# A retention loop on 8 cores: the tail of each chunk issued inside the next chunk

## The chip, the cores and the metric

The kernel runs on the 8 NeuronCores of one Trainium2 chip. Each core handles 2 of the 16 sequences of 2048 tokens with the same program, and no core waits for another. The metric is the device time of the slowest core in microseconds. Times from the profile are of one execution, on its slowest core, core 0.

## The reference

A decoder trunk of two layers. Layer 0 mixes tokens by multi-scale retention, chunk by chunk; layer 1 by a causal convolution. Both add a small cross-attention over 256 memory positions, gate the result and project it out.

```python
for i in range(DEPTH):                       # DEPTH = 2
    h = rmsnorm(x, norm_pre_g[i])
    if i % N_MIXERS == 0:
        branch, xq, gate = retention_branch(h @ ret_w_in[j], positions)
    else:
        branch, xq, gate = conv_branch(h @ conv_w_in[j], ...)
    xa = memory_attention(xq, mem_k, mem_v)
    y = jnp.concatenate([branch, xa], axis=-1) * jax.nn.silu(gate)
    x = x + rmsnorm(y @ w_out, norm_post_g[i])
```

The part that the change touches is the scan over chunks of 128 tokens, with 8 heads, 128 wide in q and k and 192 wide in v, the normalisation of each head's output, and the product with the gate:

```python
def step(state, qkv):
    qn, kn, vn = qkv
    scores = jnp.einsum('bihd,bjhd->bhij', qn, kn) * intra[None]
    inner = jnp.einsum('bhij,bjhv->bihv', scores, vn)
    cross = jnp.einsum('bihd,bhdv->bihv', qn, state) * xi[None, :, :, None]
    new_state = state * chunk_decay[None, :, None, None] + jnp.einsum(
        'bjhd,bjhv->bhdv', kn * zeta[None, :, :, None], vn)
    return new_state, inner + cross
...
o = ((o - mu) * lax.rsqrt(var + EPS)).reshape(b, s, BRANCH_WIDTH)
```

## The kernel before

A core works through its 2 sequences in groups of 512 tokens, 4 groups each, so 8 groups in all. For a group, layer0 and then layer1 run to the end before the next group starts. Weights come from HBM in blocks of 1 MB through three buffers (WS); the SyncE queue issues them.

In layer0 the group is normalised and transposed, then Q and K (rotated), V, the queries of the memory attention (xqT) and the gate (yT, feature-major, after silu) are projected. Then comes the retention loop over the 4 chunks of 128 tokens (line 678), then the load of the output weights Wo, mem_attn and out_proj.

The order on each engine is that in which the Python code issues the operations. Every operation names what it reads and writes; class Prog turns that into semaphore waits, and each engine's stream is run in the order of issue. Names of the form psN are PSUM banks, and an operation that reads a bank counts as writing it, so two users of a bank always follow each other. mm_group (line 494) issues most matmuls, all recorded under line 499.

One chunk c of the retention loop, with bi = c % 2 choosing the buffers:

- Head. PE transposes the 8 blocks of Q into bank 0 and the 8 of K into bank 1 (L687). DVE multiplies bank 0 by xi into qT (L692); ACT copies bank 1 into kT (L696).
- Two halves, hh = 0 and 1, of four heads each. PE computes four score blocks into bank 2 (L708), DVE multiplies them by the mask into ST (L712), PE computes the four outputs, from ST and V (L724) and from qT and the state (L725), into banks 3 and 4 (first half) or 5 and 6 (second). PE computes the state's increment in two pairs into bank 7 (L738), each followed by DVE's update of the state (L748); ACT copies the state to bf16 (L752). Then the statistics: DVE sums (L764), ACT squares and sums (L772), small DVE operations (L775 to L782), a power on POOL (L784), a last small DVE operation (L786). ACT normalises the four heads out of PSUM into ON (L797). All this is issued for half 0 before anything of half 1.
- Tail. PE transposes the 12 blocks of ON into banks 0 and 1, 8 and 4 of them (L809). ACT copies bank 0 and then bank 1 into ontT (L819), and DVE multiplies each part into the gate yT (L822).

After the loop mem_attn starts with scores into banks 0 and 1, which ACT turns into exponentials (L537); out_proj begins with a small POOL operation (fence, L399) that waits for the output weights.

Of the kernel before, what the change touches and what calls it, by code (L numbers as in the profile page):

```python
# [9 lines left out]
BF16 = mybir.dt.bfloat16  # L10
I32 = mybir.dt.int32
AF = mybir.ActivationFunctionType
# [10 lines left out]
NCH = 4  # L23
# [4 lines left out]
DBG_STAGE = 99  # L28
SKIP = set()
# [175 lines left out]
def build_program(nseq, seqlen, layers=(0, 1)):  # L205
# [32 lines left out]
    with ExitStack() as st:  # L238
        P = Prog(nc, st)
# [14 lines left out]
        def a32(off_bytes, shape):  # L254
            n = int(np.prod(shape))
            return arena32[:, off_bytes // 4: off_bytes // 4 + n]
# [8 lines left out]
        t1b = [a32(46 * KB + i * 2 * KB, [512]) for i in range(2)]  # L265
# [15 lines left out]
        ARENA_KEYS = []  # L281

        xqT = P.sb("xqT", [128, 4, T], BF16)
        yT = P.sb("yT", [128, 16, T], BF16)
        pT = [P.sb(f"pT{i}", [128, T], BF16) for i in range(2)]
        rinv = P.sb("rinv", [128, T], F32)
        ontT = P.sb("ontT", [128, 12, 128], BF16)
# [4 lines left out]
        ident = P.sb("ident", [128, 128], BF16)  # L292
# [23 lines left out]
        psum16 = psum.bitcast(BF16)  # L316

        def bank(i):
            return psum[:, i, :]

        def bank16(i):
            return psum16[:, i, :]
# [79 lines left out]
        for g in range(ng):  # L402
            ang, red, r = rtmp
            P.dve(lambda e, g=g: e.tensor_tensor(
                out=ang[:], in0=posf[:, g * NCH:(g + 1) * NCH].unsqueeze(2).broadcast_to([128, NCH, 64]),
                in1=invf[:].unsqueeze(1).broadcast_to([128, NCH, 64]), op=ALU.mult),
                reads=["posf", "invf"], writes=["rt0"])
            for which, shift in ((1, 0.0), (0, math.pi / 2)):
                def f_red(e, shift=shift):
# [6 lines left out]
                    out=red[:], in0=ang[:], scalar1=shift, scalar2=1.0 / TWO_PI, op0=ALU.add, op1=ALU.mult),  # L416
                    reads=["rt0"], writes=["rt1"])
                P.dve(lambda e: e.tensor_scalar(out=r[:], in0=red[:], scalar1=MAGIC, scalar2=None, op0=ALU.add),
                      reads=["rt1"], writes=["rt2"])
                P.dve(lambda e: e.tensor_scalar(out=red[:], in0=r[:], scalar1=-MAGIC, scalar2=-TWO_PI,  # L420
                                                op0=ALU.add, op1=ALU.mult),
                      reads=["rt2"], writes=["rt1"])
                P.dve(lambda e, shift=shift: e.scalar_tensor_tensor(
                    out=r[:], in0=ang[:], scalar=shift, in1=red[:], op0=ALU.add, op1=ALU.add),
                    reads=["rt0", "rt1"], writes=["rt2"])
                P.dve(lambda e: e.tensor_scalar(out=red[:], in0=r[:], scalar1=3.14159, scalar2=-3.14159,
                                                op0=ALU.min, op1=ALU.max),
                      reads=["rt2"], writes=["rt1"])
                P.act(lambda e, which=which: e.activation(out=rope[:, which], in_=red[:], func=AF.Sin),
                      reads=["rt1"], writes=[f"rope{which}"])  # L430
            P.act(lambda e: e.mul(out=rope[:, 2], in_=rope[:, 1], mul=-1.0), reads=["rope1"], writes=["rope2"])
            P.dma("sp", "ropest", lambda e, g=g: e.dma_start(
                out=rope_s[:, :, g * NCH:(g + 1) * NCH, :].rearrange("w p c d -> p w c d"), in_=rope[:]),
                reads=["rope0", "rope1", "rope2"], writes=[f"rope_s{g}"])
# [176 lines left out]
        def layer0(gi, gs, tok0):  # L611
# [8 lines left out]
            for blk in range(4):  # L620
# [4 lines left out]
                for c in range(NCH):  # L625
                    bk = IPB[(blk * NCH + c) % len(IPB)]
# [8 lines left out]
                        out=t14, in0=p4, in1=cosb[:, c, :].unsqueeze(1).unsqueeze(1).broadcast_to([128, 4, 2, 64]),  # L635
                        op=ALU.mult), reads=[f"ps{bk}", "rope"] + ARENA_KEYS, writes=[f"t1_{c % 2}"])

                    def frot(e, c=c, p4=p4, t24=t24):
# [6 lines left out]
                        out=dst[:, c, col0:col0 + 512], in0=t1, in1=t2, op=ALU.add),  # L645
                        reads=[f"t1_{c % 2}", f"t2_{c % 2}"] + ARENA_KEYS, writes=[f"{dkey}{c}"])
# [3 lines left out]
            for vb in range(3):  # L650
                w, wk = w_next()
                for c in range(NCH):
                    bk = IPB[(vb * NCH + c) % len(IPB)]
# [21 lines left out]
            if gs == 0:  # L675
                P.dve(lambda e: e.memset(state[:], 0.0), writes=["state0", "state1"])
                P.pool(lambda e: e.memset(state_bf[:], 0.0), writes=["stbf0", "stbf1"])
            for c in (range(NCH) if DBG_STAGE > 5.5 or DBG_STAGE < 4.9 else ([1, 2, 3] if DBG_STAGE == 5.4 else range(int(round((DBG_STAGE - 5.0) * 10)) + 1))):
                bi = c % 2
                for (src, skey, dstT, dkey, bk, scaled) in ((Qb, "Q", qT[bi], f"qT{bi}", 0, True),  # L680
                                                            (Kb, "K", kT[bi], f"kT{bi}", 1, False)):
# [9 lines left out]
                    if scaled:  # L691
                        P.dve(lambda e, pb=pb, dstT=dstT: e.tensor_tensor(  # L692
                            out=dstT, in0=pb.rearrange("p (h t) -> p h t", h=NH), in1=xi[:], op=ALU.mult),
                            reads=[f"ps{bk}", "xi"] + ARENA_KEYS, writes=[dkey])
                    else:
                        P.act(lambda e, pb=pb, dstT=dstT: e.activation(  # L696
                            out=dstT, in_=pb.rearrange("p (h t) -> p h t", h=NH), func=AF.Copy),
                            reads=[f"ps{bk}"] + ARENA_KEYS, writes=[dkey])
                if DBG_STAGE < 4.1:
                    continue  # L700
                for hh in range(2):
                    hs = list(range(4 * hh, 4 * hh + 4))
                    ST = STb[2 * bi + hh]
                    skey = f"ST{2 * bi + hh}"
                    def fs(e, hs=hs, bi=bi):
# [7 lines left out]
                        out=ST, in0=bank(2).rearrange("p (h t) -> p h t", h=4), in1=mask[:, 4 * hh:4 * hh + 4, :],  # L713
# [17 lines left out]
                    if not last_chunk:  # L731
                        for pp in range(2):
# [10 lines left out]
                            def fst(e, hs=hs, pp=pp):  # L743
                                ins = None
                                for n in (2 * pp, 2 * pp + 1):
# [7 lines left out]
                                                           in_=state[:, 4 * hh:4 * hh + 4, :], func=AF.Copy),  # L753
                              reads=[f"state{hh}"], writes=[f"stbf{hh}"])
                    if DBG_STAGE < 4.4 or "stats" in SKIP:
# [9 lines left out]
                        out=sm.rearrange("p (b h) -> p b h", b=2), in_=o4, axis=AX.X, op=ALU.add),  # L765
                        reads=okeys, writes=[ksm])

                    def fsq(e, sq=sq, ob=ob):
                        ins = None
                        for n in range(4):  # L770
# [7 lines left out]
                          reads=[kmu], writes=[knm])  # L778
                    P.dve(lambda e, sq=sq, nm=nm, rs=rs: e.scalar_tensor_tensor(
                        out=rs, in0=sq, scalar=1.0 / DV, in1=nm, op0=ALU.mult, op1=ALU.subtract),  # L780
                        reads=[ksq, knm], writes=[krs])
                    P.dve(lambda e, rs=rs: e.tensor_scalar(out=rs, in0=rs, scalar1=EPS, scalar2=None, op0=ALU.add),  # L782
                          reads=[krs], writes=[krs])
# [3 lines left out]
                        out=nm, in0=mu, scalar=-1.0, in1=rs, op0=ALU.mult, op1=ALU.mult),  # L787
                        reads=[kmu, krs], writes=[knm])
                    if DBG_STAGE < 4.5 or "fap" in SKIP:
                        continue  # L790
                    ON = ONb[bi]
# [6 lines left out]
                                               scale=rs[:, n:n + 1], bias=nm[:, n:n + 1])  # L798
                        return ins
                    P.act(fap, reads=okeys + [krs, knm] + ARENA_KEYS, writes=[f"ON{bi}_{hh}"])  # L800
                if DBG_STAGE < 4.6 or "tr2" in SKIP:
                    continue
                ON = ONb[bi]
                pbig = psum16[:, 0:2, :].rearrange("p a b -> p (a b)")

                def ftr2(e, ON=ON):
                    ins = None
                    for m in range(12):
                        ins = e.transpose(out=pbig[:, m * 128:(m + 1) * 128], in_=ON[:, m * 128:(m + 1) * 128],  # L809
                                          identity=ident[:])  # L810
                    return ins
                P.pe(ftr2, reads=[f"ON{bi}_0", f"ON{bi}_1", "ident"] + ARENA_KEYS, writes=["ps0", "ps1"])
                if DBG_STAGE < 4.7 or "gate" in SKIP:
                    continue
                ontb = t1b[bi].bitcast(BF16) if False else None
                for (m0, m1, bk) in ((0, 8, 0), (8, 12, 1)):
                    nm_ = m1 - m0
                    tmpb = ontT[:, m0:m1, :]
                    P.act(lambda e, bk=bk, nm_=nm_, tmpb=tmpb: e.activation(  # L819
                        out=tmpb, in_=bank16(bk)[:, 0:nm_ * 128].rearrange("p (m t) -> p m t", m=nm_), func=AF.Copy),  # L820
                        reads=[f"ps{bk}"], writes=[f"ontT{bk}"])
                    P.dve(lambda e, c=c, m0=m0, m1=m1, tmpb=tmpb: e.tensor_tensor(  # L822
                        out=yT[:, m0:m1, c * 128:(c + 1) * 128], in0=tmpb,
                        in1=yT[:, m0:m1, c * 128:(c + 1) * 128], op=ALU.mult),
                        reads=[f"ontT{bk}"] + [f"yT{m}" for m in range(m0, m1)],
                        writes=[f"yT{m}" for m in range(m0, m1)])
            if "pad" in SKIP:
                for i in range(60):
                    if "padscale" in SKIP:
                        P.act(lambda e: e.activation(out=xtmp[:, 0:16], in_=rinv[:, 0:16], func=AF.Copy, scale=zs[:, 0:1]),  # L830
                              reads=["rinv", "zs"], writes=["xtmp"])
                    elif "padbias" in SKIP:
                        P.act(lambda e: e.activation(out=xtmp[:, 0:16], in_=rinv[:, 0:16], func=AF.Identity, bias=zs[:, 0:1]),
                              reads=["rinv", "zs"], writes=["xtmp"])
                    else:
                        P.act(lambda e: e.activation(out=xtmp[:, 0:16], in_=rinv[:, 0:16], func=AF.Copy),
                              reads=["rinv"], writes=["xtmp"])
# [113 lines left out]
        for s in range(nseq):  # L951
            mem_kv(s)
            for gs in range(ngs):
                gi = s * ngs + gs
                tok0 = s * seqlen + gs * T
                for c in range(NCH):
                    P.dma("sp", f"xl{c}", lambda e, c=c, tok0=tok0: e.dma_start(
                        out=X[:, c, :], in_=x_d[tok0 + c * 128: tok0 + (c + 1) * 128, :]), writes=[f"X{c}"])
                P.dma("sp", "ropeld", lambda e, gi=gi: e.dma_start(
                    out=rope[:], in_=rope_s[:, :, gi * NCH:(gi + 1) * NCH, :].rearrange("w p c d -> p w c d")),  # L960
                    reads=[f"rope_s{gi}"], writes=["rope", "rope0", "rope1", "rope2"])
                if 0 in layers:
                    layer0(gi, gs, tok0)
                if 1 in layers:
                    layer1(gi, gs, tok0)
# [55 lines left out]
```

How the kernel before makes its waits and increments, by code:

```python
                def body(eng, stream=stream, fin=fin):  # L164
                    for waits, fn, inc in stream:
                        for s, v in waits.items():
                            eng.wait_ge(sems[s], v)
                        ins = fn(eng)
                        if inc is not None:
                            if isinstance(ins, (list, tuple)):
                                for x in ins:
                                    x.then_inc(sems[inc[0]], inc[1])
                            else:
                                ins.then_inc(sems[inc[0]], inc[1])
                    if fin:
                        for s, v in fin.items():
                            eng.wait_ge(sems[s], v)
```

## Time and profile before

| | us |
|---|---|
| median of two runs | 5132.24 |
| the two runs | 5124.04, 5140.44 |
| the profiled execution, its own time | 5163.29 |
| its span on the slowest core | 5161.7 |
| its shortest span on a core | 4992.9 |
| busy on the slowest core: PE | 3226.9 (63%) |
| PE's weight loads | 1446.8 (28%) |
| ACT | 1748.4 (34%) |
| DVE | 1671.8 (32%) |
| POOL | 315.1 (6%) |

The span runs from the first to the last instruction of a core. Busy times are sums over the whole span and average over stages with different limits. PE is the matmul engine, PEld its weight loads, ACT is ScalarE, DVE VectorE, POOL GpSimd. A line number names the line of the kernel that issued an instruction. In the chain of waits each piece of time is put down to the instruction that the following work waited for.

### The profile page before, as it was taken

How to read it: one execution, taken by the hardware profiler on the slowest of the kernel's cores; microseconds unless marked ns; L12 is line 12 of the kernel's file. 1: busy time of each engine (PE TensorE's matmuls, PEld its weight loads, DVE VectorE, ACT ScalarE, POOL GpSimd, SP SyncE). 2: the span in 40 equal slices, each digit the busy share in tenths (PEclk: the TensorE clock that was granted, in tenths of full speed). 3: DMA queues.
4: the chain of work that ended last, by engine and by line, in shares of the span. 5: the costliest groups of instructions: out<-in, count | busy, mean ns of one | idle time of the engine just before them, and what ended most of it. 6: DMA issues, size and time to landing. Idle time of an engine off the chain costs nothing.

```text
span 5161.7 us, 44244 instructions; the slowest of 8 cores (4992.9 to 5161.7 us)
## 1 busy us (share of the span) xinstructions
PE 3226.9 (63%) x13806; PEld 1446.8 (28%) x14048; DVE 1671.8 (32%) x3779; ACT 1748.4 (34%) x4184; POOL 315.1 (6%) x350
## 2 busy tenths in 40 slices
PE   0074856568483864659567596565948479483884
PEld 0032322323132322323123232232313233132331
DVE  1134234232434235231332313523243232434224
ACT  0033352424333352333513335142442324333252
POOL 1010001000010001100011000100001000010000
PEclk9986987679695997758767578677968578695786
DMA  9992202112030202202022020221202101030101
GB/s 140 141 178 53 90 6 97 65 49 74 33 134 33 90 1 85 82 33 90 23 78 90 33 90 1 93 74 49 74 33 102 60 38 57 33 128 39 66 1 49
DMA packets 84518, 346.15 MB, mean 67 GB/s; under 512 B 6848, under 2 KB 47040, under 8 KB 56000
## 3 DMA queue, kind: packets, MB, share of 16 engines
q1 hardware_dynamic: 49744, 308.64, 16.9%
q0 software_dynamic: 34544, 34.67, 6.4%
q8 instruction: 117, 1.92, 0.2%
q14 instruction: 113, 0.93, 0.1%
HBM read 358.04 MB, written 54.53 MB: 80 GB/s over the span
## 4 chain that ended last, share of the span: by engine, by line
PE 53%; ACT 19%; DVE 14%; issue 9%; DMA 3%; POOL 2%; DVEq 0%; ACTq 0%; SPq 0%; another core or an unknown queue 0%; POOLq 0%
PE psum L499 38%; ACT arena L888 8%; PE psum L903 7%; DVE rinv L542 4%; ACT junk L772 2%; DVE state L748 2%; DMA WS<-win_s 2%; ACT arena L942 1%; DMA X<-x 1%; DVE arena L940 1%; ACT arena L906 1%; POOL small L784 1%; DVE arena L938 1%; ACT arena L797 1%; PE psum L687 1%
## 5 line engine op out<-in xcount | busy, mean ns | idle before, releaser
L499 PE MATMUL psum<-hT,WS 128*128 128x512 bf16 (+1 forms) x4080 | 993.9, 408 | 42.6 <-DMA WS<-win_s 22.3
L499 PEld LDWEIGHTS psum<-hT,WS 128*128 128x128 bf16 x4160 | 429.9, 104 | 603.0 <-issue 329.7
L499 PE MATMUL psum<-arena,yT 128*128 128x512 bf16 x2008 | 509.7, 419 | 87.6 <-DVE yT L545 84.9
L878 DVE TENSOR_SCALAR arena<-identf,dw 128x128 bf16<-128x128 f32 x1536 | 309.8, 282 | 776.0 <-PE psum L895 775.7
L903 PE MATMUL psum<-gluT,arena 128*128 128x512 bf16 x1408 | 358.4, 408 | 158.5 <-ACT arena L888 156.7
L888 ACT ACTIVATE arena<-ident,dw 128x128 bf16<-128x128 bf16 x1440 | 429.6, 389 | 0.0
L499 PE MATMUL psum<-WS,hT 128*128 128x512 bf16 x1782 | 418.6, 397 | 3.8 <-issue 1.8
L499 PE MATMUL psum<-pT,memv 128*128 128x512 bf16 x128 | 63.7, 600 | 556.7 <-ACT pT L537 380.6
L895 PE MATMUL psum<-gluT,arena 128*128 128x512 bf16 x1504 | 377.9, 404 | 2.3
L499 PEld LDWEIGHTS psum<-arena,yT 128*128 128x128 bf16 x2048 | 214.9, 106 | 388.4 <-issue 253.1
L571 ACT ACTIVATE junk<-psum 128x512 bf16<-128x512 f32 x128 | 76.4, 597 | 598.7 <-PE psum L499 598.7
L542 DVE RECIPROCAL rinv<-psum 128x512 f32<-128x512 f32 x64 | 214.9, 3358 | 132.5 <-PE psum L499 132.5
L499 PEld LDWEIGHTS psum<-WS,hT 128*128 128x128 bf16 x1824 | 185.4, 102 | 234.4 <-issue 68.5
L604 ACT ACTIVATE yT<-psum 128x512 bf16<-128x512 f32 x256 | 151.9, 597 | 287.9 <-PE psum L499 286.6
L903 PEld LDWEIGHTS psum<-gluT,arena 128*128 128x128 bf16 x1440 | 140.9, 102 | 375.8 <-issue 295.9
L895 PEld LDWEIGHTS psum<-gluT,arena 128*128 128x128 bf16 x1536 | 156.6, 102 | 207.5 <-issue 105.5
L664 ACT ACTIVATE arena<-psum,zs 128x192 bf16<-128x192 f32 (+2 forms) x320 | 99.8, 387 | 335.4 <-PE psum L499 335.4
L485 PE MATMUL psum<-ident,hb 128*128 128x128 bf16 x512 | 64.8, 306 | 232.6 <-ACT hb L477 221.5
L724 PE MATMUL psum<-arena 128*128 128x192 bf16 x256 | 78.4, 343 | 205.4 <-DVE arena L712 205.4
L906 ACT ACTIVATE arena<-psum,dwb 128x512 f32<-128x512 f32 x96 | 66.0, 687 | 396.0 <-PE psum L903 396.0
L692 DVE TENSOR_TENSOR arena<-psum,xi 128x1024 bf16<-128x1024 bf16 x32 | 39.2, 1224 | 457.5 <-PE psum L687 454.5
L809 PE MATMUL psum<-ident,arena 128*128 128x128 bf16 x384 | 46.0, 308 | 225.3 <-ACT arena L797 225.3
(114 smaller groups left out, 3254.6 us busy)
## 6 DMA issues: line engine op xcount, KB each, us to landing
WS<-win_s SPq DMA_DIRECT2D x184, 1024.0 KB, 5.1
arena<-wout_s SPq DMA_DIRECT2D x32, 2048.0 KB, 8.2
X<-x SPq DMA_DIRECT2D x32, 512.0 KB, 6.2
out<-X SPq DMA_DIRECT2D x32, 512.0 KB, 2.6
win_s<-ret_w_in POOLq DMA_DIRECT2D x12, 1024.0 KB, 107.2
win_s<-conv_w_in POOLq DMA_DIRECT2D x11, 1024.0 KB, 175.0
WS<-wkv_s SPq DMA_DIRECT2D x4, 1024.0 KB, 8.2
wout_s<-ret_w_out POOLq DMA_DIRECT2D x2, 2048.0 KB, 166.0
```

The costliest lines, as they stand in the source:

```text
L499: ins = e.matmul(out_ap, lhsT=l, rhs=r, start=(i == 0), stop=(i == n - 1))
L542: P.dve(lambda e: e.reciprocal(out=rinv[:], in_=bank(3)), reads=["ps3"], writes=["rinv"])
L604: P.act(lambda e, mc=mc, bk=bk: e.activation(out=yT[:, mc, :], in_=bank(bk), func=AF.Silu), reads=[f"ps{bk}"], writes=[f"yT{mc}"])
L664: ins = e.activation(out=Vb[:, c, lo:hi], in_=bank(bk)[:, lo - 512 * vb: hi - 512 * vb], func=AF.Copy, scale=zs[:, h:h + 1])
L724: e.matmul(o, lhsT=ST[:, n, :], rhs=Vb[:, c, h * DV:(h + 1) * DV], start=True, stop=False)
L748: ins = e.scalar_tensor_tensor(out=state[:, h, :], in0=state[:, h, :], scalar=cdec[h], in1=o, op0=ALU.mult, op1=ALU.add)
L772: ins = e.activation(out=junk[:, n * DV:(n + 1) * DV], in_=o, func=AF.Square, accum_out=sq[:, n:n + 1])
L878: ins = e.tensor_scalar(out=diagA[:, j, :], in0=identf[:], scalar1=dw[:, cb, j:j + 1], scalar2=None, op0=ALU.mult)
L888: ins = e.activation(out=diagB[:, j, :], in_=ident[:], func=AF.Copy, scale=dw[:, cb, 16 + j:17 + j])
L895: ins = e.matmul(bank(bk), lhsT=diagA[:, j, :], rhs=gluT[:, cb, j:j + T], start=(j == 0), stop=False)
L903: ins = e.matmul(bank(bk), lhsT=diagB[:, j, :], rhs=gluT[:, cb, k:k + T], start=False, stop=(j == 14))
L906: P.act(lambda e, cb=cb, bk=bk: e.activation(out=convT[:, cb, :], in_=bank(bk), func=AF.Identity, bias=dwb[:, cb:cb + 1]), reads=[f"ps{bk} ...
```

## The change

The loop body is cut into three functions, head(c), halves(c, list of halves) and tail(c), which issue what the three parts above issued. Their order is new: chunk 0 is issued as head and both halves; then for c = 1, 2, 3 come head(c), half 0 of c, the tail of c - 1, half 1 of c; the tail of chunk 3 is last.

The tail itself is changed as well. It works in two passes of 6 blocks each, where it had 8 and 4, and both passes use bank 2, where it had banks 0 and 1: PE transposes 6 blocks, ACT copies them out, DVE multiplies them into the gate, and then the same again.

The diff without the debugging switches that it removes, with the head and the halves left out where only their indentation or loop header changes:

```diff
-            for c in (range(NCH) if ... ):
+            def head(c):
                 bi = c % 2
...
-                for hh in range(2):
+            def halves(c, hh_list):
+                bi = c % 2
+                for hh in hh_list:
...
+            def tail(c):
+                bi = c % 2
                 ON = ONb[bi]
-                pbig = psum16[:, 0:2, :].rearrange("p a b -> p (a b)")
-
-                def ftr2(e, ON=ON):
-                    ins = None
-                    for m in range(12):
-                        ins = e.transpose(out=pbig[:, m * 128:(m + 1) * 128], in_=ON[:, m * 128:(m + 1) * 128],
-                                          identity=ident[:])
-                    return ins
-                P.pe(ftr2, reads=[f"ON{bi}_0", f"ON{bi}_1", "ident"] + ARENA_KEYS, writes=["ps0", "ps1"])
-                for (m0, m1, bk) in ((0, 8, 0), (8, 12, 1)):
-                    nm_ = m1 - m0
+                for p_ in range(2):
+                    m0, m1 = 6 * p_, 6 * p_ + 6
+
+                    def ftr2(e, ON=ON, m0=m0, m1=m1):
+                        ins = None
+                        for m in range(m0, m1):
+                            ins = e.transpose(out=bank16(2)[:, (m - m0) * 128:(m - m0 + 1) * 128],
+                                              in_=ON[:, m * 128:(m + 1) * 128], identity=ident[:])
+                        return ins
+                    P.pe(ftr2, reads=[f"ON{bi}_0", f"ON{bi}_1", "ident"], writes=["ps2"])
                     tmpb = ontT[:, m0:m1, :]
-                    P.act(lambda e, bk=bk, nm_=nm_, tmpb=tmpb: e.activation(
-                        out=tmpb, in_=bank16(bk)[:, 0:nm_ * 128].rearrange("p (m t) -> p m t", m=nm_), func=AF.Copy),
-                        reads=[f"ps{bk}"], writes=[f"ontT{bk}"])
+                    P.act(lambda e, tmpb=tmpb: e.activation(
+                        out=tmpb, in_=bank16(2)[:, 0:6 * 128].rearrange("p (m t) -> p m t", m=6), func=AF.Copy),
+                        reads=["ps2"], writes=[f"ontT{p_}"])
                     P.dve(lambda e, c=c, m0=m0, m1=m1, tmpb=tmpb: e.tensor_tensor(
                         out=yT[:, m0:m1, c * 128:(c + 1) * 128], in0=tmpb,
                         in1=yT[:, m0:m1, c * 128:(c + 1) * 128], op=ALU.mult),
-                        reads=[f"ontT{bk}"] + [f"yT{m}" for m in range(m0, m1)],
+                        reads=[f"ontT{p_}"] + [f"yT{m}" for m in range(m0, m1)],
                         writes=[f"yT{m}" for m in range(m0, m1)])
+
+            head(0)
+            halves(0, [0, 1])
+            for c in range(1, NCH):
+                head(c)
+                halves(c, [0])
+                tail(c - 1)
+                halves(c, [1])
+            tail(NCH - 1)
```

## Rows read from the trace of the kernel before

**Rows 1.** Spans and mean granted clock of the cores
```profile
core 0: 5161.7 us, clock 0.761
...
die 0 (median of its cores): 5157.3 us, clock 0.766
die 1 (median of its cores): 4999.0 us, clock 0.802
```

**Rows 2.** Busy time by stage, core 0: projections, retention loop
```profile
core 0: us, PE busy (x) PEld busy (x) DVE busy (x) ACT busy (x) POOL busy (x), PEclk, DMA share, GB/s
2044.00:2128.00 84.00, 83.41 (x379) 37.98 (x386) 24.88 (x50) 25.00 (x60) 20.32 (x16) 0.99 0.39 138
2128.00:2234.00 106.00, 34.53 (x243) 25.88 (x242) 37.55 (x100) 42.11 (x118) 8.07 (x8) 0.52 0.11 39
```

**Rows 3.** Groups by line and shape, whole span: busy us, mean ns | idle before
```profile
L819 ACT ACTIVATE ontT<-psum 128x1024 bf16<-128x1024 bf16 x32 | 32.7, 1023 | 53.7 <-PE psum L809 53.7
L819 ACT ACTIVATE ontT<-psum 128x512 bf16<-128x512 bf16 x32 | 19.0, 592 | 0.0
L692 DVE TENSOR_TENSOR arena<-psum,xi 128x1024 bf16<-128x1024 bf16 x32 | 39.2, 1224 | 457.5 <-PE psum L687 454.5
L822 DVE TENSOR_TENSOR yT<-ontT,yT 128x1024 bf16<-128x1024 bf16 x32 | 22.1, 692 | 148.1 <-ACT ontT L819 148.1
L822 DVE TENSOR_TENSOR yT<-ontT,yT 128x512 bf16<-128x512 bf16 x32 | 13.4, 418 | 0.0
```

**Rows 4.** Chain of waits over one chunk: start us, us, what
```profile
2150.90 1.45 PE psum L809 x12
...
2166.39 0.70 DVE arena L712
...
2175.24 0.17 DVE small L786
...
2175.50 1.73 ACT arena L797 x4
2177.23 0.14 issue
2177.36 1.45 PE psum L809 x12
...
2178.90 1.03 ACT ontT L819
...
2180.07 1.88 PE psum L687 x16
2182.03 1.03 ACT arena L696
2183.06 0.14 issue
2183.20 0.60 PE psum L708 x4
```

**Rows 5.** All instructions in order of time, middle and end of that chunk
```profile
2161.17 0.63 PE L708 MATMUL psum<-arena 128*128 128x128 bf16 x4
...
2166.28 0.16 DVE L786 SCALAR_TENSOR_TENSOR small<-small 128x4 f32<-128x4 f32 x1 [1.25 <-POOL small L784]
...
2166.54 1.72 ACT L797 ACTIVATE arena<-psum,small 128x192 bf16<-128x192 f32 x4 [2.12 <-DVE small L786]
...
2167.23 0.32 PE L724 MATMUL psum<-arena 128*128 128x192 bf16 x1 [5.42 <-DVE arena L712]
...
2177.36 1.44 PE L809 MATMUL psum<-ident,arena 128*128 128x128 bf16 x12 [7.02 <-ACT arena L797]
```

**Rows 6.** The same view at the loop's start, just behind the projections
```profile
2128.14 1.06 PE L687 MATMUL psum<-ident,arena 128*128 128x128 bf16 x16
```

**Rows 7.** The same view from the last tail to the memory attention
```profile
2228.70 1.72 ACT L797 ACTIVATE arena<-psum,small 128x192 bf16<-128x192 f32 x4 [2.12 <-DVE small L786]
...
2233.75 0.59 PE L499 MATMUL psum<-xqT,memkT 128*128 128x512 bf16 x1 [1.75 <-ACT ontT L819]
2233.93 1.28 ACT L537 ACT_TABLE_LOAD   x1 [0.32 <-remote]
2235.23 1.09 ACT L537 ACTIVATE pT<-psum 128x512 bf16<-128x512 f32 x2
...
2237.83 0.10 POOL L399 MEMSET fdummy<- 128x1 f32 x1 [9.49 <-DMA arena<-wout_s]
```

**Rows 8.** Chain of waits at the start of the output projection
```profile
2263.12 8.96 PE psum L499 x26
```

**Rows 9.** Chain of waits: a full stretch at either speed
```profile
2056.27 10.74 PE psum L499 x49
...
2272.18 13.04 PE psum L499 x49
```

**Rows 10.** Chain of waits, the last of the slow stretches
```profile
4900.82 13.04 PE psum L499 x49
```

More of the change, by code:

```diff
@@ L677, in layer0 @@
                 P.pool(lambda e: e.memset(state_bf[:], 0.0), writes=["stbf0", "stbf1"])
-            for c in (range(NCH) if DBG_STAGE > 5.5 or DBG_STAGE < 4.9 else ([1, 2, 3] if DBG_STAGE == 5.4 else range(int(round((DBG_STAGE - 5.0) * 10)) + 1))):
+            def head(c):
                 bi = c % 2
@@ L698, in layer0 @@
                             reads=[f"ps{bk}"] + ARENA_KEYS, writes=[dkey])
-                if DBG_STAGE < 4.1:
-                    continue
-                for hh in range(2):
+            def halves(c, hh_list):
+                bi = c % 2
+                for hh in hh_list:
                     hs = list(range(4 * hh, 4 * hh + 4))
@@ L800, in layer0 @@
                     P.act(fap, reads=okeys + [krs, knm] + ARENA_KEYS, writes=[f"ON{bi}_{hh}"])
-                if DBG_STAGE < 4.6 or "tr2" in SKIP:
-                    continue
+            def tail(c):
+                bi = c % 2
                 ON = ONb[bi]
-                pbig = psum16[:, 0:2, :].rearrange("p a b -> p (a b)")
-                def ftr2(e, ON=ON):
-                    ins = None
-                    for m in range(12):
-                        ins = e.transpose(out=pbig[:, m * 128:(m + 1) * 128], in_=ON[:, m * 128:(m + 1) * 128],
-                                          identity=ident[:])
-                    return ins
-                P.pe(ftr2, reads=[f"ON{bi}_0", f"ON{bi}_1", "ident"] + ARENA_KEYS, writes=["ps0", "ps1"])
-                if DBG_STAGE < 4.7 or "gate" in SKIP:
-                    continue
-                ontb = t1b[bi].bitcast(BF16) if False else None
-                for (m0, m1, bk) in ((0, 8, 0), (8, 12, 1)):
-                    nm_ = m1 - m0
+                for p_ in range(2):
[7 more added lines that the diff above has]
+                    P.pe(ftr2, reads=[f"ON{bi}_0", f"ON{bi}_1", "ident"], writes=["ps2"])
                     tmpb = ontT[:, m0:m1, :]
-                    P.act(lambda e, bk=bk, nm_=nm_, tmpb=tmpb: e.activation(
-                        out=tmpb, in_=bank16(bk)[:, 0:nm_ * 128].rearrange("p (m t) -> p m t", m=nm_), func=AF.Copy),
-                        reads=[f"ps{bk}"], writes=[f"ontT{bk}"])
+                    P.act(lambda e, tmpb=tmpb: e.activation(
+                        out=tmpb, in_=bank16(2)[:, 0:6 * 128].rearrange("p (m t) -> p m t", m=6), func=AF.Copy),
+                        reads=["ps2"], writes=[f"ontT{p_}"])
                     P.dve(lambda e, c=c, m0=m0, m1=m1, tmpb=tmpb: e.tensor_tensor(
```

## The prediction

> **What bounds the kernel now.** I read first the spans and granted clocks of the cores. The slowest core of the profiled execution took 5161.7 us, and that execution's own time is 5163.3 us, 1.6 more for what lies around the span. The two runs shown as before took 5124.0 and 5140.4 us, median 5132.2, so the profile is 31 us above the median. The reader should see in [rows 1] that this spread has a visible partner: cores 0 to 3 were granted a clock of 0.77 and took 5157 us, cores 4 to 7 were granted 0.80 and took 4999 us. All sums below are differences, so I add them to the span of one execution and carry the difference over to the median.
>
> Then the busy time by stage. In [rows 2] the projections ahead of the retention loop keep PE busy for 83.4 of 84 us, while in the 106 us of one group's four chunks no engine is busy even half of the time (ACT 42.1 us, DVE 37.6, PE 34.5). The loop is bound by a chain of waits that hops between engines, and that chain alone decides what the change is worth. There are 8 such groups, 32 chunks, and the two wide copies of L819 appear 32 times each [rows 3].
>
> Then the chain of waits in one chunk and its seam to the next [rows 4]. One chunk lasts 26.46 us (L809 at 2150.90 and at 2177.36). Two places matter. I measure both from the small DVE instruction of L786, which ends the statistics of a half.
>
> The seam: from L786 at 2175.24, ACT normalises the second half (L797, 1.73 us), PE transposes the 12 blocks (L809), ACT copies the first 8 out (L819, 1.03), PE transposes Q and K of the next chunk (L687, 1.88), ACT copies kT out (L696, 1.03), and at 2183.20 the next scores start (L708): 7.96 us.
>
> The middle: from L786 of the first half at 2166.28, DVE goes on at once with the mask of the second half at 2166.39 and PE starts that half's outputs (L724) at 2167.23: 0.95 us. The scores that this mask needs had been ready for 4.6 us [rows 5]: L708 of the second half ran at 2161.17. ACT's normalisation of the first half (2166.54) lies beside this path, not on it.
>
> **The change, part by part.** *The seam becomes shorter.* The tail no longer stands between L797 and the head. PE's transposes of Q and K of the next chunk follow the last state matmuls directly; their banks were emptied long before, so they run in PE's idle time while the statistics are worked out (PE sat idle 7.02 us ahead of L809 [rows 5]). DVE's multiplication into qT (1.22 us by [rows 3]) starts after L786 and ends 1.4 us after it, beside ACT. What is left is 0.26 us from L786 to L797, 1.73 for L797, 1.03 for the copy of kT, and 0.14 of hand-over to PE, the issue time before L708 in [rows 4]: 3.16 us. The gain is 7.96 - 3.16 = 4.80 us, at three seams of a group.
>
> *The middle becomes longer.* The tail of the chunk before is issued after the whole first half, L797 included, and before the second half. So ACT's first tail copy is queued behind L797 of the first half, whatever PE has ready. Both groups of 6 blocks use bank 2, and so do the scores of the second half: the second group waits for the first copy, the scores wait for the second. On DVE both gate multiplications stand ahead of the mask. PE's queue is held too: nothing behind the second group of transposes can pass it, outputs and state update of the second half included.
>
> The new path from L786 of the first half: 0.26 to L797, 1.73 for L797 (1.99); first copy of 6 blocks 0.81 (2.80); hand-over to PE 0.14 (2.94); 6 transposes 0.80 (3.74); hand-over to ACT 0.09 (3.83); second copy 0.81 (4.64); 0.14 (4.78); four score matmuls 0.60 (5.38); 0.09 (5.47); mask 0.70 (6.17); 0.14 (6.31); then L724. It was 0.95, so the loss is 5.36 us. The second gate multiplication (0.56) ends at 4.64 + 0.09 + 0.56 = 5.29, just before the mask could start at 5.47, and costs nothing. Chunk 0 has no tail in its middle, so a group pays this three times.
>
> Prices not seen: a copy of 768 bf16 elements out of PSUM. The rows show 592 ns for 512 and 1023 for 1024 [rows 3]; I take the middle, 0.81 us, and keep 0.59 and 1.02 as ends. The gate multiplication likewise lies between 418 and 692 ns: 0.56. Six transposes: 16 take 1.88 us and 12 take 1.45 in the loop [rows 4], 0.107 more for each, so 1.45 - 0.65 = 0.80. Just after the dense stage 16 took 1.06 [rows 6], so the low end is 6/16 of that, 0.40. PE is at a granted 0.52 over the loop [rows 2], which is the 1.2 GHz level nearly throughout, so I stay at 0.80.
>
> *The last tail.* Before, L797 ended at 2230.43 and the first exponential of the memory attention started at 2235.23, 4.80 us later [rows 7]. After: 0.14 + 0.80 + 0.09 + 0.81 + 0.14 + 0.80 + 0.09 + 0.81 = 3.68, then the table load of 1.28 and its hand-over: 5.0. The first attention scores need banks 0 and 1, now free early, and are ready 3.4 us after L797. The loss is 0.2 us a group.
>
> *Rest.* The number of instructions of every kind stays the same. No DMA is moved; the loads of Wo wait for the last readers of Q, K, V and qT as before, and the fence behind them ended at 2237.83, 25 us ahead of the first output projection at 2263, which hides some microseconds of shift either way [rows 7, 8].
>
> **The sum.** For a group: -3 x 4.80 + 3 x 5.36 + 0.2 = -14.40 + 16.08 + 0.2 = +1.9 us. Eight groups: +15 us. The profiled span would be 5177, its own time 5178, the median 5132.2 + 15 = 5147 us. In other words, a chunk in steady state goes from 26.46 to about 27.0 us. Unknown prices: both copies at their ends move the 24 middles by 24 x 0.43 = 10 us and the 8 last tails by 3.5; transposes at the fast level take off 24 x 0.40 + 8 x 0.80 = 16. The mechanism alone thus gives -15 to +29 us, 5117 to 5161. The runs shown differ by 8 us from their median each way.
>
> **The rivals.** *The tail is hidden (faster).* PE sat idle 5.42 us ahead of L724 in the middle [rows 5], and ACT 2.12 ahead of L797. If the tail ran there, only the seam would change: 8 x (-14.40 + 0.2) = -114 us, 5018 us. It speaks for it that all the tail's data are ready by then. It speaks against it that every row of ACT follows the order of its program, and L797 stands ahead of the tail copy; also two copies with six transposes between them need 2.65 us where ACT has 2.12. Chance 0.07. The Trainium skill ("Perfetto Trace Analysis", Optimization Strategy) says that interleaving regimes with different bottlenecks may improve a kernel; that advice would lead one to this rival. The Trainium skill ("TensorE: Matmul & The Clock Gate", on the 32x32 sub-arrays and queue depths) also says that ACT and DVE are strictly first in, first out; by that rule the time is that of my sum, and the trace agrees: DVE kept the mask 4.6 us behind finished scores.
>
> *The seam does not shrink (slower).* If something else held the next head, a late bank or qT, the middle's loss would stand alone: 8 x (16.08 + 0.2) = +130 us, 5262 us. It decides as soon as less than 1.1 of the 4.80 us is gained at a seam: 24 x 3.7 us plus 15 is the 2%. Against it: banks 0 and 1 have no other reader left, and qT is ready 1.7 us ahead of kT. Chance 0.04.
>
> *The granted clock moves.* In the dense stages 49 matmuls take 10.74 us or 13.04 us [rows 9]; on core 0 the chain has 62 full stretches of the one and 32 between 2272 and 4901 us of the other [rows 10]. The change shifts the cores by a microsecond or two per group and adds no PE work, so I expect no trend. Each stretch that changes level costs or returns 2.30 us; with +15 from the sum it takes 38 more slow ones to reach +2%: 5235 us. If all went back, as on cores 4 to 7, the time would be near 4999 + 16 = 5015 us. Chance 0.04 slower and 0.05 faster.
>
> **How the numbers follow.** My forecast has 0.80: 5147 us, with its own range 5109 to 5169 (5117 - 8 and 5161 + 8). The range reaches further toward what half a move of the clock to either side would do: 5095 to 5180, the upper end being the profiled execution's own time plus 15. Left outside are the hidden tail, the unshortened seam and a full move of the clock, 0.2 together. Two per cent, 103 us, is about what a measurement of this kernel can tell from no change. Faster by that: 0.07 and a little of the clock, 0.08. Slower: 0.06. Within: 0.86.
>
> **What would show it.** Right: L708 of the next chunk starts 3.2 us after L786 of the second half; L724 of the second half starts 6.3 us after L786 of the first; ACT's first tail copy sits right behind L797; L687 runs while the statistics are made; a chunk repeats every 27.0 us. Wrong: a tail copy ahead of L797, a copy of 768 outside 0.59 to 1.02 us, or a kT copy that waits for PE.

## The result: 0.2% slower, as the two terms nearly cancel

| | before | changed |
|---|---|---|
| median | 5127.75 us (21 runs) | 5143.78 us (24 runs) |
| ratio, 95% interval | | 1.0021 (1.0011 to 1.0031) |
| profiled execution, its own time | 5163.3 us | 5144.7 us |
| its span on the slowest core | 5161.7 us | 5143.1 us |

The ratio stands for +10.8 us, 5.6 to 15.9 by its interval. A second measurement of the changed kernel, beside the variants below, gave 1.0030 (1.0006 to 1.0054), and the kernel before against itself gave 0.9977 (0.9956 to 0.9999), so a few tenths of a per cent is where this measurement ends, and the ratio alone doesn't show a change of 0.2%. In some executions a die is granted a lower clock for part of the time and the run is some per cent longer; ratios with an interval leave those out, and where a variant has no such ratio I compare the spans of the cores with the highest clock.

That comparison also shows why the profiled span fell while the kernel became slower. The spans and granted clocks of the cores, changed kernel:

```profile
core 0: 5011.3 us, clock 0.803
core 1: 5128.5 us, clock 0.779
core 2: 5010.1 us, clock 0.804
core 3: 5143.1 us, clock 0.783
core 4: 5009.7 us, clock 0.801
core 5: 5019.3 us, clock 0.799
```

Cores at 0.80 took 5010 to 5025 us (cores 6 and 7 are the upper of these, median of the six 5015), where such cores took 4999 before [rows 1]: +16 us. On the occasion of experiment 7, in the executions that its ratios count, such cores have a median of 5014 us with the change and 4998 without it: +16 again. Cores 1 and 3 are 113 and 128 us behind for a reason of their own, told at the end.

The chain of waits at a seam and through the middle of the next chunk, core 3 (start us, us, what):

```profile
2204.34 0.17 DVE small L786
...
2206.32 0.92 ACT arena L696
2207.25 0.14 issue
2207.38 0.60 PE psum L708 x4
...
2216.93 0.18 DVE small L786
...
2218.92 0.71 ACT ontT L815
2219.63 0.14 issue
2219.76 0.81 PE psum L810 x6
...
2220.66 0.82 ACT ontT L815
2221.48 0.14 issue
2221.62 0.60 PE psum L708 x4
...
2222.31 0.70 DVE arena L712
...
2223.15 0.32 PE psum L724
```

The first two groups of lines answer to the seam in [rows 4]. From L786 at 2204.34 to the next scores at 2207.38 it is 3.04 us, where it was 7.96. L809 and L687 have left the chain: the transposes of Q and K ran at 2199.22, beside the statistics. The rest answers to the middle in [rows 5]: from L786 at 2216.93 to L724 at 2223.15 it is 6.22 us, where it was 0.95. The tail (L810, L815) now sits there, in a chain of its own: copy, transposes, copy, scores, mask.

All instructions in order of time at the same place show the queueing (in brackets the idle time before, and what ended it):

```profile
2211.82 0.84 PE L810 MATMUL psum<-ident,arena 128*128 128x128 bf16 x6
...
2217.19 1.73 ACT L797 ACTIVATE arena<-psum,small 128x192 bf16<-128x192 f32 x4 [2.12 <-DVE small L786]
2218.80 0.82 ACT L815 ACTIVATE ontT<-psum 128x768 bf16<-128x768 bf16 x1
2219.72 0.56 DVE L818 TENSOR_TENSOR yT<-ontT,yT 128x768 bf16<-128x768 bf16 x1 [2.63 <-ACT ontT L815]
2219.76 0.80 PE L810 MATMUL psum<-ident,arena 128*128 128x128 bf16 x6 [7.11 <-ACT ontT L815]
```

PE had finished the first six transposes at 2212.66, and ACT came to them at 2218.80, 6.1 us later, directly behind L797. ACT had been idle for 2.12 us of that. PE sat idle for 7.11 us, until that copy had emptied bank 2.

### The profile page after: what moved, and what is told of

Same layout as the page of the kernel before. It is cut to its first block, busy times and chain, and to the rows that moved or that the text cites. A ratio compares the mean times of both kernels' runs of the same rounds, so it can differ in the third digit from the quotient of the medians.

```text
span 5143.1 us, 44486 instructions; the slowest of 8 cores (5009.7 to 5143.1 us)
## 1 busy us (share of the span) xinstructions
PE 3165.3 (62%) x14048; PEld 1432.9 (28%) x14048; DVE 1674.9 (33%) x3779; ACT 1752.5 (34%) x4184; POOL 315.5 (6%) x350
## 4 chain that ended last, share of the span: by engine, by line
PE 52%; ACT 20%; DVE 14%; issue 9%; DMA 3%; POOL 2%; DVEq 0%; ACTq 0%; SPq 0%; POOLq 0%
PE psum L499 37%; PE psum L908 9%; ACT arena L893 8%; DVE rinv L542 4%; ACT junk L772 2%; DMA WS<-win_s 2%; ACT arena L797 2%; DVE state L748 2%; DMA X<-x 1%; ACT arena L947 1%; DVE arena L945 1%; ACT arena L911 1%; POOL small L784 1%; DVE arena L943 1%; PE psum L738 1%
## 5 line engine op out<-in xcount | busy, mean ns | idle before, releaser
L499 PE MATMUL psum<-hT,WS 128*128 128x512 bf16 (+1 forms) x4160 | 924.7, 386 | 47.0 <-DMA WS<-win_s 32.2
L499 PEld LDWEIGHTS psum<-hT,WS 128*128 128x128 bf16 x4160 | 412.8, 100 | 555.7 <-issue 89.6
L908 PE MATMUL psum<-gluT,arena 128*128 128x512 bf16 x1440 | 437.9, 471 | 189.4 <-ACT arena L893 189.4
L499 PE MATMUL psum<-arena,yT 128*128 128x512 bf16 x2048 | 481.9, 401 | 84.9 <-DVE yT L545 84.9
L499 PE MATMUL psum<-WS,hT 128*128 128x512 bf16 x1824 | 406.5, 386 | 0.0
L900 PE MATMUL psum<-gluT,arena 128*128 128x512 bf16 x1536 | 347.7, 378 | 0.0
L908 PEld LDWEIGHTS psum<-gluT,arena 128*128 128x128 bf16 x1440 | 161.1, 116 | 465.1 <-issue 381.7
L900 PEld LDWEIGHTS psum<-gluT,arena 128*128 128x128 bf16 x1536 | 148.9, 97 | 184.3 <-issue 1.9
L810 PE MATMUL psum<-ident,arena 128*128 128x128 bf16 x384 | 52.2, 308 | 236.0 <-ACT ontT L815 179.6
L692 DVE TENSOR_TENSOR arena<-psum,xi 128x1024 bf16<-128x1024 bf16 x32 | 39.2, 1225 | 430.2 <-PE psum L687 429.9
```

The lines of the kernel that those rows point to most:

```text
L499: ins = e.matmul(out_ap, lhsT=l, rhs=r, start=(i == 0), stop=(i == n - 1))
L900: ins = e.matmul(bank(bk), lhsT=diagA[:, j, :], rhs=gluT[:, cb, j:j + T], start=(j == 0), stop=False)
L908: ins = e.matmul(bank(bk), lhsT=diagB[:, j, :], rhs=gluT[:, cb, k:k + T], start=False, stop=(j == 14))
```

## The experiments

Each variant starts from the changed kernel, but for the kernel before in 7; 9 puts 6 and 8 together. Each ratio and each "less than before" is against the kernel before. "Undisturbed cores" are those at the highest granted clock in the variant's profile; the kernel before has 4999 us there, and 4997 when measured beside the variants.

**1. The tail in banks of its own.** The main line of the difference to the changed kernel (the addresses of the transposes and ACT's copies follow it into banks 0 and 1):

```diff
-                    P.pe(ftr2, reads=[f"ON{bi}_0", f"ON{bi}_1", "ident"], writes=["ps2"])
+                    P.pe(ftr2, reads=[f"ON{bi}_0", f"ON{bi}_1", "ident"], writes=[f"ps{p_}"])
```

> The changed kernel, but the two passes of the tail use banks 0 and 1 instead of sharing bank 2 with the scores. Theory of the queues (the middle is lost because ACT's tail copies stand behind L797 and DVE's gate multiplications stand ahead of the mask): the scores of the second half no longer wait, the second copy follows the first directly, but the mask still waits for the second gate multiplication. L724 of the second half then starts 4.9 us after L786 of the first (6.2 in the changed kernel, 0.95 before). Against the kernel before: 24 x (3.9 - 4.85) for middles and seams and 8 x (-0.8) for the last tail, about -30 us, ratio 0.994. Rival, the shared bank is the whole cost: L724 goes back to about 1 us after L786 and the time falls by 24 x 4.85, ratio 0.977.

Measured: median 5093.8 us beside 5122.4, which is 0.994; six undisturbed cores took 4948 to 4964 us, about 40 less than before, where 30 were expected. The same place in its trace, core 5:

```profile
2181.32 0.16 DVE L786 SCALAR_TENSOR_TENSOR small<-small 128x4 f32<-128x4 f32 x1 [1.25 <-POOL small L784]
2181.57 1.73 ACT L797 ACTIVATE arena<-psum,small 128x192 bf16<-128x192 f32 x4 [2.12 <-DVE small L786]
2183.18 1.52 ACT L815 ACTIVATE ontT<-psum 128x768 bf16<-128x768 bf16 x2
2184.10 1.26 DVE L818 TENSOR_TENSOR yT<-ontT,yT 128x768 bf16<-128x768 bf16 x2 [2.62 <-ACT ontT L815]
2185.28 0.68 DVE L712 TENSOR_TENSOR arena<-psum,mask 128x512 bf16<-128x512 f32 x1
2186.11 0.32 PE L724 MATMUL psum<-arena 128*128 128x192 bf16 x1 [8.00 <-DVE arena L712]
```

The scores were ready at 2178, and still the mask came at 2185.28, right behind the gate multiplications in DVE's queue. L724 starts 4.79 us after L786, 4.9 expected. So sharing bank 2 was 1.4 of the 5.3 us, and 3.8 stay with a bank of its own; the trace puts them down to the order of issue on ACT and DVE, and experiment 5 takes them away by that order. The kernel was measured again on another occasion:

> The changed kernel with its tail in banks 0 and 1 once more, for an interval. Theory of the queues: ratio 0.994. The shared bank as the whole cost: 0.977.

Its median was 5151 beside 5121 us, with six runs spread from 5078 to 5223; it gives no verdict, but its undisturbed cores repeat the reading, 4956 to 4969 us, about 36 less than before.

**2. The new tail in the old order.**

```diff
-            head(0)
-            halves(0, [0, 1])
-            for c in range(1, NCH):
-                head(c)
-                halves(c, [0])
-                tail(c - 1)
-                halves(c, [1])
-            tail(NCH - 1)
+            for c in range(NCH):
+                head(c)
+                halves(c, [0, 1])
+                tail(c)
```

> The new tail alone (two passes of 6 blocks through bank 2), in the old order head, half 0, half 1, tail. Theory: banks 0 and 1 are free, so the next head's transposes follow the second pass; from L786 to the next scores 7.9 us as before, only the last tail loses 0.2 us a group. Ratio 1.000 (0 to +3 us). Rival, the 6+6 split or the shared bank is what made the changed kernel slower: ratio 1.002 or more and a longer seam.

Measured: ratio 0.9997 (0.9984 to 1.0010). From L786 to the next scores it is 7.86 us (2188.25 to 2196.11) beside 7.96. The next scores use bank 2 here too, but the last copy has emptied it at 2193.93, 2.2 us before they start. So the new form of the tail costs nothing in the old place; the shared bank costs its 1.4 us only in the new one.

**3. The seam alone.** The call `tail(c - 1)` is left out.

> The changed kernel without the tails of chunks 0, 1 and 2 of each group (their outputs are not transposed and not multiplied into the gate, so this work is left out); only the last chunk's tail is done. It shows the seam alone. Theory: L786 to the next L708 3.0 us, the middle 0.95 us as before; 24 x -4.85 + 8 x 0.2 = -115 us, ratio 0.978. Rival, the granted clock or something outside the loop takes back what the loop gives: ratio above 0.985 though the loop is 14.5 us shorter in each group.

Measured: six undisturbed cores took 4875 to 4888 us, 115 less than the 4997 before, as worked out. In its trace a seam takes 3.04 us (2149.47 to 2152.51) and the middle behind it 0.95 (2162.06 to 2163.01). The median, 5046 us beside 5122, is of four runs from 4994 to 5099 and gives no verdict. The seam's gain is real and reaches the end of the kernel; on these cores it was worth 2.3%, and the changed kernel gave all of it back in the middle.

**4. The same three functions, another place for the call.**

```diff
                 head(c)
-                halves(c, [0])
                 tail(c - 1)
-                halves(c, [1])
+                halves(c, [0, 1])
```

with the tail in banks 5 and 6, which are free there.

> All work done. The tail of the chunk before is called between the next chunk's head and its first half, and uses banks 5 and 6. Theory: L797, then ACT's copy of kT, then both tail copies; PE's 12 transposes stand ahead of the scores and DVE's two gate multiplications ahead of the first mask, which starts about 1.35 us later than without a tail. The middle is 0.95 us again. 24 x (-4.85 + 1.35) - 8 x 0.8 = -90 us, ratio 0.982. Rival, wherever the whole tail is put its full chain of 4 us is paid: ratio 0.995 or more.

Measured: ratio 0.9828 (0.9810 to 0.9847), six undisturbed cores near 4904 us, 93 less than before. In its trace L692 and L696 come directly behind the statistics and the tail fills the time around the first scores; the first mask waits for the gate multiplications, and nothing in the middle waits. The arithmetic is that of the changed kernel: the line on which `tail` is called, and the banks that it uses, decided between +0.2% and -1.7%. Experiment 1, with banks of its own in the middle, stands at -0.6%, so the larger part goes with the call.

**5. The tail cut into a moving part and a gating part.** Transposes and copies are issued behind ACT's squares of half 0, the gate multiplications behind the mask of half 1.

```diff
                     P.act(fsq, reads=okeys, writes=["junk", ksq])
+                    if prev is not None and hh == 0:
+                        tail(prev, "move")
```

> All work done. The tail of the chunk before is cut: PE's transposes and ACT's two copies (banks 0 and 1) are issued inside half 0 right behind ACT's squares, the gate multiplications on DVE behind the mask of half 1. Theory of the queues: ACT has 2.1 us idle between the squares and L797, the copies take 1.5 together, so the middle is 0.95 us again and the seam stays at 3.0: 24 x -4.85 + 8 x -0.8 = -123 us, ratio 0.976. Rival, the tail's work itself has to be paid somewhere in the chunk: 24 x 1.5 us less gain, ratio 0.983 or more.

> The kernel with the cut tail once more, for an interval: ratio 0.976 (theory: both the seam's gain and the middle kept). Rival as before: 0.983 or more.

Measured: the first time six undisturbed cores took 4864 to 4879 us, 124 less than before; the second time five took 4865 to 4891 with a median of 5007.5 us beside 5120.9, 0.978. The six runs of the first time were spread from 4993 to 5164 us, their median 5112 says little. Here L801 is the normalisation and L821 the tail copy, L790 and L726 are the old L786 and L724:

```profile
2159.29 1.53 ACT L821 ACTIVATE ontT<-psum 128x768 bf16<-128x768 bf16 x2
...
2161.28 0.16 DVE L790 SCALAR_TENSOR_TENSOR small<-small 128x4 f32<-128x4 f32 x1 [1.25 <-POOL small L788]
2161.39 0.69 DVE L712 TENSOR_TENSOR arena<-psum,mask 128x512 bf16<-128x512 f32 x1
2161.54 1.73 ACT L801 ACTIVATE arena<-psum,small 128x192 bf16<-128x192 f32 x4 [0.72 <-DVE small L790]
2162.00 1.02 DVE L825 TENSOR_TENSOR yT<-ontT,yT 128x768 bf16<-128x768 bf16 x2
2162.23 0.32 PE L726 MATMUL psum<-arena 128*128 128x192 bf16 x1 [4.15 <-DVE arena L712]
```

Both copies now stand in ACT's idle time while POOL works, which shrank from 2.12 to 0.72 us, and L726 starts 0.95 us after L790, exactly as before the change. This is the rival "the tail is hidden", made true by the order of issue and by banks that nothing else is waiting for.

**6. The halves interleaved as well.** On top of 5, the parts of a chunk are issued so that only one half's statistics lie on the chain (some lines joined here):

```python
def chunk(c, prev):
    scores(c, 0)
    if prev is not None: tail(prev, "move")
    outputs(c, 0); update(c, 0, 0)
    scores(c, 1); update(c, 0, 1)
    if prev is not None: tail(prev, "gate")
    state_copy(0); sums(0)
    outputs(c, 1); update(c, 1, 0); update(c, 1, 1)
    state_copy(1); moments(0); sums(1)
    normalise(c, 0); moments(1); normalise(c, 1)
```

> All work done. On top of the cut tail the two halves of a chunk are interleaved: scores and mask of half 1 are issued before the statistics of half 0, the tail's transposes and copies behind the first mask, its gate multiplications behind the state update of half 0, and the statistics of both halves at the end. Theory: a chunk was bound by the chain through both halves' statistics one after the other; now only one lies on it, and the chunk repeats every 16 us instead of 26.5. 32 x -10.5 = -336 us, ratio 0.935 (0.92 to 0.95). Rival, ACT with 10.5 us of work a chunk or the order on DVE holds it near 20 us: ratio 0.96.

Measured: ratio 0.9476 (0.9462 to 0.9489). A chunk repeats every 17.8 and 17.3 us (L708 at 2088.62, 2106.43, 2123.77), against 16 expected. The trace puts the miss on ACT between 2095.91 and 2105.25, though no variant tested this: squares, state copy, squares, normalisation, a wait of 1.13 us, normalisation. The moments of half 0 wait for its squares ahead of the sums of half 1 on DVE, so ACT's second squares start only at 2099.53.

**7. Controls.** The kernel before and the changed kernel, unchanged, on the same occasion.

> The kernel before, unchanged, as a control of the measurement: ratio 1.000 with all cores but those with a lowered clock in the convolution near 4995 us.

> The changed kernel, unchanged, on the chip of the other variants. Theory: per group three seams at 3.0 us, three middles at 6.2, last tail 0.2 longer; 24 x (5.27 - 4.9) + 2 = +10 us, ratio 1.002.

Measured: 0.9977 and 1.0030, with the intervals given at the start.

**8. The convolution's wait.** This one asks about the cores that are 113 and 128 us behind, and the last section has its lines. The retention loop is that of the changed kernel; 4 of the 15 matrices that ACT builds for a block of the convolution are built by DVE, and the matmuls (PE) wait for both.

```diff
-                    for j in range(15):
+                    for j in range(11):
                         ins = e.activation(out=diagB[:, j, :], in_=ident[:], func=AF.Copy, scale=dw[:, cb, 16 + j:17 + j])
+                def fdc(e, cb=cb):
+                    ins = None
+                    for j in range(11, 15):
+                        ins = e.tensor_scalar(out=diagB[:, j, :], in0=identf[:], scalar1=dw[:, cb, 16 + j:17 + j], scalar2=None,
+                                              op0=ALU.mult)
+                    return ins
+                P.dve(fdc, reads=["identf", "dw"], writes=["diagC"])
```

> The changed kernel with the retention loop untouched; in the convolution 4 of the 15 diagonal matrices that ACT builds are built by DVE. The slowest cores of several runs took 115 us more than their neighbours, and there the 15 matmuls of L908 take 5.09 us and not 3.40 after a wait of 2.0 us for ACT. Theory: the wait lets the granted clock fall on some cores, and the slowest core is one of them; with a wait of about 0.8 us the block repeats every 7.6 us instead of 8.8 on every core (96 x -1.2 = -115) and no core is left at 10.5: about -230 us on the slowest core, ratio 0.955 (0.95 to 0.965), cores within 30 us of each other. Rival, the lowered clock of these cores has nothing to do with the wait: all cores gain 115, the slow ones stay 115 behind, ratio 0.978.

Measured: ratio 0.9615 (0.9591 to 0.9638). The two of its four runs that the ratio counts took 4919 and 4923 us, all cores of both between 4898 and 4921. Those cores gained 105 us on the 5014 of the changed kernel, where 115 were expected, and none was left behind; the rival, 0.978, is out.

**9. Both together.** Experiments 6 and 8 in one kernel, which beats both kernels of this case.

> All work done: the interleaved halves and the split of the diagonal matrices together. The two touch different layers, so they should add: -270 and -230 us against the kernel before, ratio about 0.905.

Measured: ratio 0.9055 (0.9033 to 0.9077). The two of its four runs that the ratio counts took 4633 and 4636 us; the median of all four is 4680. In the profile all eight cores lie within 23 us:

```profile
core 4: 4634.6 us, clock 0.825
...
core 7: 4612.0 us, clock 0.831
```

## Why the prediction was right

**The seam.** Predicted 3.16 us after L786, measured 3.04, with 3.32 at one of the three seams of that group, where L797 began 0.28 later. The 0.12 is an overlap that I had not counted: an ACT instruction starts about 0.1 us before the record of the one ahead of it ends (L696 at 2206.20 behind an L797 that lasts until 2206.33).

**The middle.** Predicted 6.31 us, measured 6.22, with the same 0.1. The copy of 768 took 0.82, between the ends 0.59 and 1.02 and on the value taken (0.81). The six transposes took 0.80, the gate multiplication 0.56, as taken from the rows. It ended at 2222.13, 0.18 ahead of the mask, so it cost nothing.

**The last tail.** Predicted 5.0 us from the end of L797 to the exponential. The trace in order of time:

```profile
2285.37 1.73 ACT L797 ACTIVATE arena<-psum,small 128x192 bf16<-128x192 f32 x4 [2.12 <-DVE small L786]
...
2290.82 1.28 ACT L537 ACT_TABLE_LOAD   x1
...
2292.11 1.09 ACT L537 ACTIVATE pT<-psum 128x512 bf16<-128x512 f32 x2
...
2292.95 0.10 POOL L399 MEMSET fdummy<- 128x1 f32 x1 [7.94 <-DMA arena<-wout_s]
```

From 2287.10 to 2292.11 it is 5.01 us, beside 4.80 in [rows 7]. The output weights are again there long before they are needed.

**The sum.** +15 us predicted, +16 on undisturbed cores, +10.8 by the ratio. The terms as this group of the trace has them, three seams of 3.04, 3.32 and 3.04 us, three middles of 6.21 to 6.22 and the last tail, come to 1.5 us a group or +12; the measurement can't tell these values apart. The steady chunk, 27.0 us predicted, takes 27.1 and 26.8 (L708 at 2207.38, 2234.49 and 2261.32). The median came out at 5143.8 against 5147, on a median of before that was itself 4.5 us lower with more runs; with runs spread from 5125 to 5378 us, a meeting within 3 us is partly luck. That both terms were needed is shown by experiments 3 and 5: the seam alone is worth -115, and the same tail placed where ACT idles costs the middle nothing.

**The rivals.** The unshortened seam did not occur. The hidden tail did not occur either. Experiment 5 shows what makes it true: the copies ahead of L797, the gate multiplications behind the mask, and banks of its own, all three together. Experiment 1 shows that the banks alone are not enough; the other two were not tried one by one. The argument that 2.65 us of copies and transposes don't fit into ACT's 2.12 holds for one shared bank only: with two banks the transposes are done before, and the copies take 1.53. A full move of the granted clock did not occur, but I had not foreseen that a second kind of clock difference, of single cores and not of a die, sets the slowest core in every undisturbed run. It struck the kernel before as well (two cores at 5107 and 5109 us in its control), so it did not touch the difference. The chances for a move of 2% do not add up: the hidden tail and the clock give 0.07 + 0.05 = 0.12 for faster, the seam and the clock 0.04 + 0.04 = 0.08 for slower, where the forecast has 0.08 and 0.06.

## What to carry to other kernels

In this kernel software pipelining was decided by the place in each engine's queue, not by what was ready. Before moving a piece, write down for every engine what it will stand behind and what will stand behind it: the best home for it is where that engine waits for a third one (here ACT while POOL works), and its producer and its consumer may need different homes. A gain at one place (4.9 us a seam) and a loss at another (5.3 us a middle) can come from one edit and cancel, so cost both before believing either; and give a moved piece PSUM banks that its new neighbours do not use.

## What was not expected of the hardware

In the executions that the ratios count, one or two of the eight cores took 84 to 135 us more than the others, mostly about 115, at a mean granted clock of 0.78 to 0.79, before and after the change, and they set the metric. The place is the convolution. The PE instructions on core 3 of the changed kernel:

```profile
2454.43 3.41 PE L908 MATMUL psum<-gluT,arena 128*128 128x512 bf16 x15 [1.89 <-ACT arena L893]
2457.68 3.62 PE L900 MATMUL psum<-gluT,arena 128*128 128x512 bf16 x16
2463.28 5.09 PE L908 MATMUL psum<-gluT,arena 128*128 128x512 bf16 x15 [1.98 <-ACT arena L893]
...
2473.81 5.09 PE L908 MATMUL psum<-gluT,arena 128*128 128x512 bf16 x15 [1.98 <-ACT arena L893]
...
2494.86 5.09 PE L908 MATMUL psum<-gluT,arena 128*128 128x512 bf16 x15 [1.98 <-ACT arena L893]
2499.78 3.62 PE L900 MATMUL psum<-gluT,arena 128*128 128x512 bf16 x16
2505.38 3.41 PE L908 MATMUL psum<-gluT,arena 128*128 128x512 bf16 x15 [1.98 <-ACT arena L893]
```

On the same core, after nearly the same wait, the 15 matmuls take 3.41 us, then 5.09 in four blocks running, then 3.41 again. A slow block takes 10.5 us with its wait, a fast one 8.8. Of the 96 blocks 66 are slow on core 3 and 62 on core 1, and 0 to 5 on the six others. At 1.69 us each that is 112 and 105 us, most of the 128 and 113 that they are behind. The weight loads show where in the block the time goes, in the first slow one:

```profile
2463.25 1.21 PEld L908 LDWEIGHTS psum<-gluT,arena 128*128 128x128 bf16 x7 [2.44 <-issue]
2464.70 0.15 PEld L908 LDWEIGHTS psum<-gluT,arena 128*128 128x128 bf16 x1 [0.24 <-issue]
2465.12 0.15 PEld L908 LDWEIGHTS psum<-gluT,arena 128*128 128x128 bf16 x1 [0.28 <-issue]
...
2467.68 0.15 PEld L908 LDWEIGHTS psum<-gluT,arena 128*128 128x128 bf16 x1 [0.28 <-issue]
2467.99 2.05 PEld L900 LDWEIGHTS psum<-gluT,arena 128*128 128x128 bf16 x10 [0.15 <-issue]
```

The first seven take 1.21 us together, the next eight (2464.70 to 2467.68) follow each other every 0.427 us, which is 512 columns at the 1.2 GHz level, and those behind them every 0.2 us again. The clock thus falls inside the block, after a part of its matmuls, and is back before the next wait. The granted clock was 0.79 over 2484 to 2500 us on core 3, and 1.00 over 2464 to 2491 us on core 0, which waits 1.95 us and takes 3.40 in the same stage.

In the kernel of experiment 9 the wait is 0.89 us; L943 is the old L908 there:

```profile
2300.32 3.40 PE L943 MATMUL psum<-gluT,arena 128*128 128x512 bf16 x15 [0.89 <-ACT arena L920]
2303.57 3.62 PE L935 MATMUL psum<-gluT,arena 128*128 128x512 bf16 x16
2308.08 3.40 PE L943 MATMUL psum<-gluT,arena 128*128 128x512 bf16 x15 [0.89 <-ACT arena L920]
```

The block repeats every 7.8 us, and none of the 96 blocks is slow on any of the eight cores, nor is one in the profile of experiment 8, where the wait is about 0.9 us too. PE's own instructions in experiment 8 are those of the changed kernel, so what PE sees of that edit is the shorter wait, and with it the slow blocks are gone. A wait of 2 us is thus part of the cause but not all of it: six cores with the same wait have hardly a slow block. What decides which core falls is open; it was not tried. It does not change from run to run at random: in the twelve executions of the changed kernel that the ratio counts it was core 1 each time, and beside experiments 1, 2, 3 and 5 the kernel before had cores 5 and 7 behind in all ten.
